# The last block's first norm as a factor on six heads' products, with the normalised halves made inside the compression steps

**Trace summary.** The page is one execution under the profiler, slowest core; times in us unless marked ns, Lnnn a source line. Parts: engine busy times, 40 slices in busy tenths (PEclk is TensorE's granted clock), DMA queues, the critical chain, the costliest instruction groups (busy, mean ns, idle before and its releaser), DMA issues.

```text
span 1450.5 us, 20972 instructions
## 1 busy us (share of the span) xinstructions
PE 1387.2 (96%) x8380; PEld 1170.1 (81%) x8380; DVE 922.5 (64%) x1625; ACT 688.0 (47%) x1190; POOL 41.6 (3%) x50
## 2 busy tenths in 40 slices
PE   5999999999999999989999999997999999999998
PEld 2576668677888888659878899996888998888878
DVE  4544765676523334478776778657667767888546
ACT  5333554224322222454455554465647756666444
POOL 0000000000000000100000000010000002000001
PEclk8999999999999999999999999999999999999999
DMA  9321353134332322433234355553643345655652
GB/s 367 136 87 58 132 174 117 44 128 171 102 102 95 108 87 87 173 110 103 73 117 146 101 198 190 185 193 91 203 146 117 103 145 164 200 189 191 200 175 73
DMA packets 57794, 202.36 MB, mean 140 GB/s; under 512 B 6272, under 2 KB 9536, under 8 KB 57696
## 3 DMA queue, kind: packets, MB, share of 16 engines
q1 hardware_dynamic: 55568, 194.01, 40.0%
q0 software_dynamic: 1760, 6.25, 1.3%
q10 hardware_dynamic: 368, 0.74, 0.2%
HBM read 199.93 MB, written 1.05 MB: 139 GB/s over the span
## 4 chain that ended last, share of the span: by engine, by line
PE 86%; DVE 8%; ACT 3%; DMA 1%; issue 1%; ACTq 0%; SPq 0%; DVEq 0%
PE gemm_bank L415 17%; PE gemm_bank L417 16%; PE gemm_bank L416 16%; PE misc_bank L415 4%; PE misc_bank L416 4%; PE misc_bank L417 4%; PE misc_bank L426 3%; PE gemm_bank L426 3%; PE gemm_bank L570 1%; PE misc_bank L570 1%; PE misc_bank L427 1%; PE gemm_bank L427 1%; PE gemm_bank L504 1%; DVE wlo L1728 1%; PE misc_bank L863 1%; PE misc_bank L822 1%
## 5 line engine op out<-in xcount | busy, mean ns | idle before, releaser
L1728 DVE TENSOR_TENSOR wlo<-raw,whi 128x1024 fp32r<-128x1024 f32 x316 | 382.9, 1223 | 73.3 <-ACT whi L1207 69.7
L1207 ACT ACTIVATE whi<-raw 128x1024 fp32r<-128x1024 f32 x316 | 332.7, 1055 | 170.1 <-PE gemm_bank L417 102.9
L415 PE MATMUL gemm_bank<-halves,wlo 128*128 128x256 f32 (+1 forms) x1152 | 374.4, 325 | 20.4 <-DVE halves L2190 5.2
L417 PE MATMUL gemm_bank<-halves,whi 128*128 128x256 f32 (+1 forms) x1152 | 358.8, 311 | 0.0
L416 PE MATMUL gemm_bank<-halves,whi 128*128 128x256 f32 (+1 forms) x1152 | 358.7, 311 | 0.0
L415 PEld LDWEIGHTS gemm_bank<-halves,wlo 128*128 128x128 f32 x1152 | 221.1, 192 | 45.5 <-issue 20.6
L417 PEld LDWEIGHTS gemm_bank<-halves,whi 128*128 128x128 f32 x1152 | 221.4, 192 | 12.1
L416 PEld LDWEIGHTS gemm_bank<-halves,whi 128*128 128x128 f32 x1152 | 221.8, 193 | 11.2 <-issue 0.7
L415 PE MATMUL gemm_bank<-arena_r,wlo 128*128 128x512 f32 (+1 forms) x320 | 108.3, 338 | 0.3 <-DVE wlo L1728 0.3
L416 PE MATMUL gemm_bank<-arena_r,whi 128*128 128x512 f32 (+1 forms) x320 | 107.6, 336 | 0.0
L417 PE MATMUL gemm_bank<-arena_r,whi 128*128 128x512 f32 (+1 forms) x320 | 107.6, 336 | 0.0
(11 more groups left out here) (419 smaller groups left out, 2278.0 us busy)
## 6 DMA issues: line engine op xcount, KB each, us to landing
raw<-in_stream SPq DMA_DIRECT2D x348, 512.0 KB, 3.4
arena<-in_stream SPq DMA_DIRECT2D x16, 512.0 KB, 11.6
x<-in_x SPq DMA_DIRECT2D x1, 1024.0 KB, 6.8
x<-in_ctx SPq DMA_DIRECT2D x1, 1024.0 KB, 10.3
y<-in_hy_decay POOLq DMA_DIRECT2D x2, 512.0 KB, 4.5
arena<-in_gm_ws POOLq DMA_DIRECT2D x2, 512.0 KB, 6.3
const_b<-in_const_b POOLq DMA_DIRECT2D x1, 763.0 KB, 6.5
y<-in_hy_w POOLq DMA_DIRECT2D x2, 256.0 KB, 4.0
```

What stands on the lines that cost most here:

```text
L415: mm(out, w_lo, r_hi, start=first, stop=False)
L417: return mm(out, w_hi, r_hi, start=False, stop=last)
L1207: act.activation(self.whi[:, t % SPLIT, :], self.raw_tile(t), ACT.Copy).then_inc(*self.mark("tile_hi", "tile_hi", t))
L1728: dve.tensor_tensor(self.wlo[:, t % SPLIT, :], self.raw_tile(t), self.whi[:, t % SPLIT, :].bitcast(F32), ALU.subtract).then_inc(*self.mark ...
```

**Old kernel.**

| what | before |
|---|---|
| median of 3 runs | 1454.32 us |
| profiled execution, span | 1451.86 us, 1450.5 us |
| busy share: TensorE, weight load, VectorE, ScalarE | 96%, 81%, 64%, 47% |
| chain that ended last: TensorE, VectorE, ScalarE | 86%, 8%, 3% |
| 976 to 983 us: TensorE busy | 3.27 of 7.00 us |
| 983 to 994 us: TensorE busy, VectorE busy, granted clock | 6.96, 8.87 of 11.00 us, 0.84 |
| 994 to 999 us: granted clock | 0.68 |
| 999 to 1010 us: TensorE, VectorE busy | 11.00, 7.18 of 11.00 us |
| 1020 to 1030 us: TensorE, VectorE busy | 8.52, 7.70 of 10.00 us |
| last tile of the first part ends, reciprocal of its norm ends | 977.86 us (its last matmul starts), 981.61 us |
| residual loop, one row on VectorE: multiply, add | 0.42, 0.42 us |
| one compression on VectorE: four adds, low half | about 0.32 each, 0.66 us |

**Reference program.**

```python
def rms_norm_2(x, g):
    y = x * lax.rsqrt(jnp.mean(x * x, axis=-1, keepdims=True) + NORM_EPS)
    return y * g

proj = rms_norm_2(x, g_mix[i]) @ w_in[i]
(q_n, kc_n, vc_n, ks_n, vs_n, kw_n, vw_n, gate_n, q_m, k_m, v_m, ...) = jnp.split(proj, IN_CUTS, axis=-1)
...
q = partial_rope(rms_norm_2(to_heads(q_in, NSA_HEADS), q_gain), pos_h)
kc = rms_norm_2(compress_blocks(to_heads(kc_in, G), pe_k, ck_w1, ck_w2), kc_gain)   # silu((blocks + pe) @ w1) @ w2
vc = compress_blocks(to_heads(vc_in, G), pe_v, cv_w1, cv_w2)
```

**Change tried.**

`x` times the norm's gain, without the norm's factor, is split into halves in a second set of slots (`raw_hi`, `raw_half`), row by row in the residual loop. zc0, zc1, head 0 and head 1 are multiplied with these raw halves in an interleaved order (`pe_late_norm`), with the sums of squares between their steps; heads 2 to 5 use the raw halves too. VectorE multiplies the products of zc0, zc1 and heads 0 to 5 by the norm's factor (`mix_r`) when it is there. The normalised halves, which head 6 and all later tiles use, are made one row in each of the eight compression tiles, through one buffer. The squares have four buffers instead of two, and the sums of the first heads come one tile later. The order of the tiles in the weight stream stays. The diff, cut to its core:

```diff
@@ -31,6 +31,8 @@
 LN_FILL = [[3, 3, 3, 3], [3, 3]]
 EARLY_SEL = 10
 KEPT_SEL = 6
+LATE_HEADS = 6
+LATE_SUMS = (1, 3, 6, 10, 17, 19, 21, 23)
 CROSS_SUMS = (18, 20, 22, 24, 25, 27, 29, 31)
 CROSS_SQ = ((0, 1, 2, 3, 4), (5,), (6, 7), ())
 CROSS_KEYS = ((0, 0), (1, 0), (2, 0), (0, 1), (1, 1), (3, 0), (2, 1), (3, 1))
@@ -387,6 +389,7 @@
         self.Ec = y[:, 9, 2 * P:2 * P + 16 * NCMP].rearrange("p (h n) -> p h n", n=NCMP)
         self.vc_blocks = y[0:8 * NCMP, 4:6, 0:TOK].rearrange("p a (h d) -> p a h d", d=64)
         self.cmp_every = y[:, 10, 0:16 * NCMP].rearrange("p (o h n) -> p o h n", o=2, h=4)
+        self.mix_r = self.sq_sum[:, TOK:ALL]
         self.cmp_stat = self.sq_sum[:, 0:32].rearrange("p (s h) -> p s h", s=2)
         self.pair_stat = [self.stat[:, 18 * e:18 * e + 18] for e in range(2)]
         self.acc2 = a[:, 0:8, TOK:ALL]
@@ -507,9 +511,11 @@
                 pe.wait_ge(*self.at("evac", T.use - 2))
             m = self.pe_feature(T, self.G[j % 2], hi, lo)
         elif kind in ("k", "q", "hy", "gu", "gate", "esel", "zc", "head", "wout", "wout2", "pgate"):
-            begun = {"k": ("h", T.l), "wout": ("merged", T.l), "zc": ("hn", "g_mix"), "wout2": ("merged", 2), "pgate": ("hn", "g_ple")}.get(kind)
+            begun = {"k": ("h", T.l), "wout": ("merged", T.l), "wout2": ("merged", 2), "pgate": ("hn", "g_ple")}.get(kind)
             if kind == "pgate" and j == 3:
                 pe.wait_ge(*self.at("rstd", "g_ple"))
+            if kind == "head" and j == LATE_HEADS:
+                begun, lead = ("hn", "g_mix"), True
             m = self.pe_feature(T, self.pe_bank(T.use), hi, lo, begun if lead else None)
         elif kind in ("v", "gv", "vm", "vsg"):
             ntt, width = T.n // P, 280 if kind == "vsg" else 512
@@ -976,8 +982,28 @@
             self.pe_cross()
             return
         self.pe.wait_ge(*self.at("rstd", ("out", l)))
-        for k in range(KT):
-            self.pe_sum(("res", l), k, n)
+        self.pe_late_norm()
+
+    def pe_late_norm(self):
+
+        quad, n = self.tiles[self.pe_next:self.pe_next + 4], 0
+        for step, (i, k) in enumerate(QUAD):
+            T = quad[i]
+            if k == 0:
+                self.pe.wait_ge(*self.at("tile_lo", T.t))
+                self.pe_bank(T.use)
+            if k == n:
+                self.pe.wait_ge(*self.at("raw_half", k))
+                n += 1
+            w, s = slice(k * P, (k + 1) * P), T.t % SPLIT
+            m = self.three(self.G[T.use % 4][:, 0:TOK], self.whi[:, s, w], self.wlo[:, s, w], self.hi(k, 1), self.lo(k, 1), k == 0, k == KT - 1)
+            if k == KT - 1:
+                m.then_inc(*self.mark("tile_used", "used", T.t))
+            if step in LATE_SUMS:
+                q = LATE_SUMS.index(step)
+                self.pe.wait_ge(*self.at("sq", ("res", 1), q))
+                self.pe.matmul(self.M[0][:, 0:TOK], self.c["mean_all"], self.late_sq(q), start=(q == 0), stop=(q == KT - 1)).then_inc(*self.mark("pe_sum", "summed", ("res", 1), q))
+        self.pe_next += 4
 
     def pe_head(self, n):
 
@@ -1091,12 +1117,16 @@
         pe.wait_ge(*self.landed("ck_w2"))
         pe.wait_ge(*self.landed("cv_w2"))
         pe.wait_ge(*self.at("rstd", ("res", 1)))
+        self.pe_tiles(1)
+        self.pe_head(0)
+        self.pe_head(1)
+        self.pe_tiles(4)
         self.pe_tiles(2)
-        self.pe_heads(3)
-        self.pe_tiles(4)
-        self.pe_heads(2)
+        self.pe_head(2)
         self.pe_cmp_turn("k")
-        self.pe_heads(1)
+        self.pe_tiles(1)
+        self.pe_head(3)
+        self.pe_head(4)
         pe.wait_ge(*self.at("hid2", "k"))
         for g in range(2):
             for o in range(2):
@@ -1286,6 +1315,13 @@
                 t = slice(s * TOK, (s + 1) * TOK)
                 m = act.activation(self.branch_out(j, s), b[:, t], ACT.Identity, bias=self.c["zero"], scale=self.mods[l][:, 16 + j, s:s + 1])
             m.then_inc(*self.mark("act_evac", "evac", T.use))
+        elif kind == "head" and j < LATE_HEADS:
+            act.wait_ge(*self.at("evac", T.use))
+            if j >= 2:
+                act.wait_ge(*self.at("head_ms", j - 2))
+            z = self.late_head(j)
+            act.activation(self.Z[:, self.SLOTS[j], :], z, ACT.Identity, bias=self.c["zero"], scale=self.c["head_gain"][:, j:j + 1]).then_inc(*self.mark("act_head", "head_z", j))
+            act.activation(self.tmp[:, 0, (j % 2) * TOK:(j % 2 + 1) * TOK], z, ACT.Square).then_inc(*self.mark("act_head", "head_zsq", j))
         elif kind == "head":
             act.wait_ge(*self.at("used", T.t))
             if j >= 2:
@@ -1500,10 +1538,21 @@
             m = act.activation(t[:, c], self.arena[:, 12 + k, c], ACT.Identity, scale=self.modA[:, k, s:s + 1], bias=self.mods[0][:, k, s:s + 1])
         m.then_inc(*self.mark("act_h", "h_sum", 0, k))
 
-    def act_hn(self, gain):
-        for k in range(KT):
-            self.act.wait_ge(*self.at("hn_sum", gain, k))
-            self.act.activation(self.hi(k, 0), self.tmp[:, (0, 1, 3, 4)[k % 4], 0:TOK], ACT.Copy).then_inc(*self.mark("act_half", "hn_hi", gain, k))
+    def late_sq(self, k):
+        return self.tmp[:, (0, 1, 3, 4)[k % 4], 0:TOK]
+
+    def late_head(self, j):
+        return self.tmp[:, 4, (j % 2) * TOK:(j % 2 + 1) * TOK]
+
+    def hn_slot(self):
+        return self.tmp[:, 2, TOK:ALL]
+
+    def cmp_row(self, T):
+        return 4 * ("k", "v").index(T.j[0]) + T.j[1]
+
+    def act_hn(self, gain, k):
+        self.act.wait_ge(*self.at("hn_sum", gain, k))
+        self.act.activation(self.hi(k, 0), self.hn_slot(), ACT.Copy).then_inc(*self.mark("act_half", "hn_hi", gain, k))
 
     def act_cross_sq(self, s, k):
 
@@ -1581,9 +1630,13 @@
             self.act_cross()
             return
         self.act_root(("out", l), n)
+        self.act_hi()
         for k in range(KT):
             act.wait_ge(*self.at("x_new", l, k))
-            self.act_sq(("res", l), k, n, self.x[:, k, 0:n]).then_inc(*self.mark("act_sq", "sq", ("res", l), k))
+            act.activation(self.hi(k, 1), self.x[:, k, 0:n], ACT.Copy, scale=self.c["g_mix"][:, k:k + 1]).then_inc(*self.mark("act_half", "raw_hi", k))
+            if k >= 4:
+                act.wait_ge(*self.at("summed", ("res", l), k - 4))
+            act.activation(self.late_sq(k), self.x[:, k, 0:n], ACT.Square).then_inc(*self.mark("act_sq", "sq", ("res", l), k))
 
     def act_pair(self, which, z):
 
@@ -1632,14 +1685,18 @@
 
     def act_block2(self):
         act, b, kc, kc_r = self.act, self.M[1], self.kc_t[:, 0, 0:NCMP], self.kc_t[:, 1, 0:NCMP]
-        self.act_root(("res", 1), TOK)
-        self.act_hn("g_mix")
+        act.wait_ge(*self.at("summed", ("res", 1), KT - 1))
+        act.activation(self.mix_r, self.M[0][:, 0:TOK], ACT.Sqrt, bias=self.c["eps"]).then_inc(*self.mark("act_root", "root", ("res", 1)))
         act.activation(self.mask[:, 0:P], self.ident, ACT.Copy, scale=0.0)
         act.activation(self.mask[:, P:2 * P], self.c["causal"], ACT.Copy).then_inc(*self.mark("act_half", "mask"))
-        self.act_tiles(2)
+        self.act_tiles(1, split=False)
+        self.act_tiles(1)
         act.wait_ge(*self.at("evac", self.tiles[self.act_done - 1].use))
         self.act_pair("k", 4)
-        self.act_tiles(3 + 4)
+        self.act_tiles(2, split=False)
+        self.act_hi()
+        self.act_hi()
+        self.act_tiles(1 + 4)
         act.wait_ge(*self.at("used", self.tiles[self.act_done - 1].t))
         self.act_pair("v", 5)
         self.act_tiles(2)
@@ -1774,10 +1831,17 @@
                 else:
                     self.own(dve.scalar_tensor_tensor(th, th, 1.0, term, ALU.add, ALU.mult))
                     dve.tensor_tensor(acc, acc, th, ALU.add).then_inc(*self.mark("dve_evac", "evac", T.use + o))
+        elif kind == "zc":
+            dve.wait_ge(*self.at("used", T.t))
+            dve.tensor_tensor(self.Z[:, 4 + j, :], b[:, 0:TOK], self.mix_r, ALU.mult).then_inc(*self.mark("dve_evac", "evac", T.use))
         elif kind == "head":
+            if 4 <= j < LATE_HEADS or j == 2:
+                self.dve_factor(j)
             if j:
                 self.dve_head(j - 1)
-        elif kind == "cmp" and j[1] == 3:
+        if kind == "cmp":
+            self.dve_hn("g_mix", self.cmp_row(T))
+        if kind == "cmp" and j[1] == 3:
             dve.wait_ge(*self.at("evac", T.use))
             dve.scalar_tensor_tensor(self.cmp_rows, self.cmp_rows, 1.0, self.cmp_lin, ALU.add, ALU.mult).then_inc(*self.mark("dve_cmp", "cmp_silu", j[0]))
         elif kind == "up":
@@ -2220,17 +2284,26 @@
             self.dve_h_lo(k)
         self.dve_lambdas()
 
-    def dve_hn(self, gain):
-        v, slots = self.dve, (0, 1, 3, 4)
-        self.dve_rstd({"g_mix": ("res", 1)}.get(gain, gain), TOK)
-        for k in range(KT + 1):
-            if k < KT:
-                t = self.tmp[:, slots[k % 4], 0:TOK]
```

(63 more changed lines are left out.)

**Forecast.** The limit passes from TensorE to VectorE's stream up to head 6: about 8 us won are given back, and head 6 ends near 1042.5 instead of 1039.86, plus 3 us. Forecast 1457 us, range 1450 to 1465.

**Outcome.** The edit hardly moved the run time (+0.4%).

The kernel after took 1460.22 us (median of 18 runs, 1457.8 to 1463.09) against 1453.68 us for the kernel before (18 runs, 1450.54 to 1458.58): ratio 1.004, 95% interval 1.0029 to 1.005. It is about 6.5 us slower, a small change but one clear of noise.

The account below looks back on a forecast made before the run.

Parts of the forecast that it names:

- the interleaved tiles with raw halves end earlier: zc0, zc1, head 0 and head 1, fed raw halves, should end near 998.5 us, with about 8 us won.
- the new reciprocal ends near 997.5 us: End of the changed norm's reciprocal, near 997.5 us, from which VectorE's stream to head 6 is counted.
- VectorE's stream from the reciprocal to the last half that head 6 reads: VectorE's splits, rotations, norm rows, factors, compressions and SiLU steps before head 6: 41 us without a stall, to 1038.8.
- TensorE has far less work there: From the new reciprocal to head 6, TensorE's own work is only some 30 us, so VectorE becomes the limit.
- the handshakes might find ScalarE in a split copy: Eight norm rows each meet a 1.06 us ScalarE copy: VectorE loses another 8 us, about 1466; over 0.5% slower 0.23.
- nothing is regained behind head 6: Behind head 6 TensorE is full again, so the loss up to there stays: plus 3 us.

**Why the prediction was right, and which term it sized too small.**

The main cause of the outcome, 1460.22 us against 1453.68: the norm's work was moved from the gap between two stages, where TensorE waited anyway, into the compression tiles, where VectorE's in-order stream feeds TensorE. There each of eight rows (a sum, ScalarE's copy, a low half) adds 1.30 us to a weight split of 1.14 us, and VectorE becomes the limit until head 6: TensorE waits 11.6 us for split halves there, none before. Put into the kernel before, with the norm left where it was, the same eight rows made the kernel slower by a ratio of 1.0034, of the 1.004 measured. Taken off VectorE in the changed kernel, they brought it back to 1.0006 (0.9994 to 1.0018).

The prediction was 1457 us in a range of 1450 to 1465, no measurable change but to the slow side; 1460.22 us were measured, 0.4% slower, with an interval (1.0029 to 1.005) that leaves no doubt of a change. The mechanism was right; one term was sized too small, the time at which the new reciprocal ends, and two errors in the stream behind it cancelled.

- That the interleaved tiles with raw halves end earlier: right in kind. They ended at 1001.64 us, not at 998.5. Counted from the start of the branch norm's reciprocal, 5.0 us and not 8 were won at that point (27.35 before, 22.38 after), and 3.3 up to head 1's sums.
- That the new reciprocal ends near 997.5 us: it ended at 1001.07. This is the term that was sized too small, since VectorE's stream to head 6 starts there. TensorE began the interleaved steps after a wait of 4.55 us, the granted clock from 983 to 994 us was 0.69, and the last four sums of squares stood behind steps that TensorE reached only from 994.74 on, when the squares had been ready for about 2 us. VectorE stood idle for 7.25 us. These 3.6 us are most of the 4.6 by which head 6 ended later than forecast (1047.10 in the chain against 1042.5), and about the 3.8 by which the median's loss (6.5 us) exceeds the 2.7 that were forecast. With the last four sums of squares moved up alone, the reciprocal ended 2.9 us sooner, at 998.20 us, but the time fell only to a ratio of 1.0033, not clearly under 1.004, so that the term's worth in the whole time is not shown by itself.
- That VectorE's stream from the reciprocal to the last half that head 6 reads is 41 us without a stall, and 44 with waits: right in the sum, 45.3 us from 1001.07 to 1046.42, but in part by luck. The 41 us were not free of stalls: a row's price of 1.39 us, read from the kernel before, held the wait for ScalarE. A row cost 1.30 us, of which 0.48 was that wait. VectorE was busy for 35.0 of the 45.3 us; 3.9 went to the eight waits in the rows and 6.4 to other waits, where about 3 had been allowed. The pieces were forecast some 2 us too high and the other waits 3 us too low.
- That TensorE has far less work there, some 30 us: it was busy for 32.9 us of those 45.3, VectorE for 35.0. By busy time the two are close; what sets VectorE apart is its waits inside the stream, and TensorE waited 11.6 us for its split weight halves.
- That the handshakes might find ScalarE in a split copy and cost another 8 us: no. Each of the eight waits was 0.48 us, 3.9 together; ScalarE had ended its split and stood idle before each of the eight copies (0.66 to 1.08 us).
- That nothing is regained behind head 6: right. From there to the end the kernel before took 410.8 us and the changed one 411.4.

The two causes, the rows and the late reciprocal, don't add up singly. With the rows off VectorE alone, head 6 came 5.0 us earlier; with the last sums of squares moved up alone (the early sums), 1.0 us; with both, 8.05 us, level with the kernel before, and the time was 0.9984 of before (0.9969 to 0.9998). In the kernel with both, heads 6 and later miss the norm's factor, so that it is a measurement and no better version. The rest of what early sums alone should have won (1.5 of 2.5 us) went to TensorE's clock: it idled for 3.0 us ahead of head 5's tile, and the tile then ran mostly at the lower of the two levels, 1.2 GHz, in 4.46 us (mean granted clock 0.63); with the idle stretch filled by 20 matmuls whose result nothing uses it took 2.97 us.

Two kernels won 2 to 3 us up to head 6 and show none of it in the whole time: that with two buffers for the rows (64.89 us instead of 67.67 to the sums behind head 6, time ratio 1.0039) and that with early sums and the filled stretch (64.80 us, 1.0033). Their profiles show where it went. In both the clock fell to its lower level near 1096 us, behind 16 matmuls of only 30 columns, and the work from the sums behind head 6 to a later wait for ScalarE's `gate`, the same in all kernels, took 58.9 us in both, 3.0 more than in the changed kernel (55.9). Open is why the clock falls there in some profiled executions and not in others; no run tried to keep it up there.

**What to carry to other kernels.**

A factor that commutes with a product lets the product start before the norm is known, but the normalised operand that later tiles need must still be made: sum the in-order stream of the engine that gets this work, its waits for other engines included, from its new start to its reader, before counting the gap that closes. Here the forecast of 44 us for VectorE's stream, against some 30 of TensorE's work, told the outcome in advance (45.3 and 32.9 were measured), while the busy times alone, 35.0 against 32.9, would hardly have done so. Then look at when that stream can begin: a reduction whose steps are interleaved with other matmuls ends as late as the step it stands behind.

**What the runs showed of the hardware.**

TensorE's granted clock fell in some executions after an idle stretch of only about 3 us between tiles that had run at 1.00: with the early sums the first matmuls of head 5's tile came every 0.11 to 0.12 us and those from 1027.22 us on every 0.21 us.

```profile
1026.64 0.28 PE L419 MATMUL gemm_bank<-halves,whi 128*128 128x256 f32 x1
1026.76 0.27 PE L420 MATMUL gemm_bank<-halves,whi 128*128 128x256 f32 x1
...
1027.43 0.41 PE L419 MATMUL gemm_bank<-halves,whi 128*128 128x256 f32 x1
1027.64 0.41 PE L420 MATMUL gemm_bank<-halves,whi 128*128 128x256 f32 x1
```

In the profiled execution of the changed kernel the clock stayed at 1.00 after an idle stretch of the same 3.0 us. The profiles of all eight kernels, one execution each, show how often it happened. The last column is the time from the sums behind head 6 to the first matmul behind a wait of 0.9 us for ScalarE's `gate`, the same work in all:

| kernel | TensorE idle just ahead of head 5's tile, or of the sums before it | that tile, granted clock over it alone | from the sums behind head 6 to `gate` |
|---|---|---|---|
| before | 1.48 us | 2.97 us, 1.00 | 55.87 us |
| changed | 3.00 | 2.98, 1.00 | 55.89 |
| rows off VectorE | 2.07 | 4.18, 0.67 | 57.33 |
| two buffers for the rows | 2.42 | 4.42, 0.63 | 58.86 |
| early sums | 3.00 | 4.46, 0.62 | 55.87 |
| before, with the rows added | 3.14 | 4.48, 0.62 | 55.88 |
| rows off VectorE and early sums | 2.08 | 4.36, 0.64 | 55.87 |
| early sums, stretch filled | 0.45 | 2.97, 1.00 | 58.87 |

Of six tiles behind an idle stretch of 2.07 to 3.14 us five ran mostly at the lower level. In the three kernels with over 57 us in the last column the clock fell without an idle stretch: near the end of, or just behind, 16 matmuls of 30 columns that TensorE ran back to back, and the matmuls of 280 columns behind them came every 0.23 us instead of every 0.13. In the other five the same 16 matmuls left the clock at 1.00. Which of the two happens in an execution is not shown to follow from the change.

The Trainium skill, "TensorE: Matmul & The Clock Gate", section "What's actually happening", has the clock gated between two levels by how busy the engine has been; the two distances between matmuls, 0.12 and 0.21 us, agree with that. A gain of 1 to 3 us ahead of such a stretch can thus be lost behind it, as 1.5 us were with the early sums and 3.0 with two buffers.
